# Moving the sparse-query projection tiles around the key transposition and the state updates of a gated linear attention

**Profiler page.** The page is one execution under the profiler, slowest core; times in us unless marked ns, Lnnn a source line. Parts: engine busy times, 40 slices in busy tenths (PEclk is TensorE's granted clock), DMA queues, the critical chain, the costliest instruction groups (busy, mean ns, idle before and its releaser), DMA issues. The chain is left out here.

```text
span 1827.1 us, 20751 instructions
## 1 busy us (share of the span) xinstructions
PE 1658.9 (91%) x7768; PEld 1305.4 (71%) x7768; DVE 927.3 (51%) x1446; ACT 490.9 (27%) x929; POOL 1001.2 (55%) x945
## 2 busy tenths in 40 slices
PE   4999999889889879999997989999798799999995
PEld 2778887666767657778886777666575588888884
DVE  7784652598763262234455823775455633132234
ACT  2211432223141121124443512433444420010011
POOL 2757753546617336758971455131373187677771
PEclk9999997989999979999999999999898899999997
DMA  9455421132212043334543642101121022222221
GB/s 359 150 191 200 149 72 67 58 141 91 92 47 93 1 143 116 121 108 170 185 159 142 230 127 70 47 24 47 46 93 69 24 92 94 105 101 93 92 70 46
DMA packets 32695, 197.55 MB, mean 108 GB/s; under 512 B 3735, under 2 KB 7591, under 8 KB 10964
## 3 DMA queue, kind: packets, MB, share of 16 engines
q1 hardware_dynamic: 26040, 179.57, 27.3%
q10 hardware_dynamic: 5836, 14.03, 2.3%
q0 software_dynamic: 720, 2.62, 0.4%
HBM read 190.90 MB, written 7.66 MB: 109 GB/s over the span
## 5 line engine op out<-in xcount | busy, mean ns | idle before, releaser
L2556 POOL TENSOR_TENSOR b_wlo<-b_raw,b_whi 128x512 fp32r<-128x512 f32 x516 | 697.3, 1358 | 70.0 <-ACT b_whi L1541 34.5
L2550 POOL TENSOR_SCALAR b_whi<-b_raw 128x512 fp32r<-128x512 f32 x420 | 309.4, 737 | 720.2 <-PE ps L444 539.2
L442 PE MATMUL ps<-b_hhi,b_whi 128*128 128x512 f32 (+1 forms) x1112 | 448.9, 404 | 25.7 <-POOL b_wlo L2556 9.4
L443 PE MATMUL ps<-b_hlo,b_whi 128*128 128x512 f32 (+1 forms) x1112 | 439.7, 395 | 0.0
L444 PE MATMUL ps<-b_hhi,b_wlo 128*128 128x512 f32 (+1 forms) x1112 | 439.4, 395 | 0.0
L442 PEld LDWEIGHTS ps<-b_hhi,b_whi 128*128 128x128 f32 x1112 | 213.8, 192 | 89.1 <-issue 37.7
L444 PEld LDWEIGHTS ps<-b_hhi,b_wlo 128*128 128x128 f32 x1112 | 213.6, 192 | 45.7
L443 PEld LDWEIGHTS ps<-b_hlo,b_whi 128*128 128x128 f32 x1112 | 214.0, 192 | 43.6 <-issue 1.2
L442 PE MATMUL ps<-b_ahi,b_whi 128*128 128x512 f32 x432 | 177.8, 411 | 10.9 <-DVE b_alo L1747 4.2
L444 PE MATMUL ps<-b_ahi,b_wlo 128*128 128x512 f32 x432 | 171.7, 397 | 0.0
L443 PE MATMUL ps<-b_alo,b_whi 128*128 128x512 f32 x432 | 171.6, 397 | 0.0
(11 more groups left out here) (345 smaller groups left out, 2101.0 us busy)
## 6 DMA issues: line engine op xcount, KB each, us to landing
b_raw<-in_stream SPq DMA_DIRECT2D x165, 1024.0 KB, 4.8
bias_near<-bias_vectors ACTq DMA_DIRECT2D x1, 2298.0 KB
b_x<-in_xT SPq DMA_DIRECT2D x1, 2048.0 KB, 13.2
b_x<-in_xT ACTq DMA_DIRECT2D x1, 2048.0 KB, 8.0
h_tokens<-b_y ACTq DMA_DIRECT2D x1, 2048.0 KB, 11.7
b_arena<-in_cw ACTq DMA_DIRECT2D x1, 2048.0 KB, 7.3
out<-b_x SPq DMA_DIRECT2D x8, 256.0 KB, 2.0
bias_compressed<-bias_vectors ACTq DMA_DIRECT2D x1, 1024.0 KB
```

The costliest lines, as they stand in the source:

```text
L442: pe.matmul(o, ahi_, bhi_, start=start, stop=False)
L443: pe.matmul(o, ahi_, blo_, start=False, stop=False)
L2550: nc.gpsimd.tensor_scalar(whi[:, s, c], raw[:, r, c], 1.0, 1.0, ALU.mult, ALU.mult)\
L2556: nc.gpsimd.tensor_tensor(wlo[:, s, c], raw[:, r, c], whi[:, s, c].bitcast(F32), ALU.subtract)\
```

**Starting point.**

| | before |
|---|---|
| median of 3 runs | 1830.27 us (1823.82 to 1838.2) |
| the profiled execution, its own time | 1828.94 us |
| its span in the trace | 1827.1 us |
| PE busy | 1658.9 us, 91% |
| DVE busy | 927.3 us, 51% |
| ACT busy | 490.9 us, 27% |
| POOL busy | 1001.2 us, 55% |

**Reference program.**

```python
def step(state, inp):                      # gated linear attention (GLA), per chunk of tokens
    qc, kc, vc, gc = inp
    b = jnp.cumsum(gc, axis=2)
    b_last = b[:, :, -1:, :]
    o_inter = jnp.einsum('bhtd,bhde->bhte', qc * jnp.exp(b), state)
    ...
    attn = jnp.einsum('bhtd,bhsd,bhtsd->bhts', qc, kc, decay)
    o = o_inter + jnp.einsum('bhts,bhse->bhte', attn, vc)
    new_state = (jnp.exp(b_last[:, :, 0, :])[..., None] * state
                 + jnp.einsum('bhsd,bhse->bhde', kc * jnp.exp(b_last - b), vc))
    return new_state, o

o_b = rms_norm(o_b, gla_norm_g) * jax.nn.silu(g_r...)        # branch b: y_b

q = rms_norm(d_q.reshape(bsz, s, DSA_HEADS, DSA_HDIM), dsa_qnorm_g)   # branch c: sparse attention
k = rms_norm(d_k.reshape(bsz, s, DSA_HEADS, DSA_HDIM), dsa_knorm_g)
y_c = dsa_attention(q, k, d_v..., d_iq..., d_ik, d_iw, rel_bias)      # top-k keys by an index score
```

**Modification.**

`dq` 2 and 3 now come ahead of the key transposition, `dq` 0 between it and the state updates, and `dq` 1 between those and the outputs `og`. No projection tile is left between `og` and `dk` 0; the sums of squares of heads 0 and 1 follow `dk` 0, those of heads 2 and 3 follow `dk` 1. The lists of banks are new, the two `dq` pieces of the weight stream change places, and ScalarE reads the `dq` tiles out at other points of its program. The products themselves are the same.

```diff
--- before.py
+++ after.py
@@ -665,15 +665,16 @@
             for m in range(4):
                 linear("gr", [m], KD, hhi, hlo, 0, "gla_r")
                 level(4 + m)
-            share_banks(main=[6, 7])
-            linear("dq", range(2), KD, hhi, hlo, 0, "dq_read")
-            share_banks(main=[0, 1, 2, 3, 4, 5])
+            share_banks(main=[6, 7, 0, 1, 2, 3, 4, 5])
+            linear("dq", range(2, 4), KD, hhi, hlo, 0, "dq_read")
             pe.wait_ge(sem("khat"), 1)
             for c in range(ST - 1):
                 o = open_bank(("khat", c), "ktok")
                 for a in range(2):
                     ins = pe.transpose(o[:, a * P:(a + 1) * P], ksc[:, a, c * P:(c + 1) * P], ident)
                 mark(ins, ("khat", c))
+            linear("dq", [0], KD, hhi, hlo, 0, "dq_read")
+            share_banks(main=[4, 5, 6, 7, 0, 1, 2])
             for c in range(ST - 1):
                 pe.wait_ge(sem("ktok"), c + 1)
                 o = open_bank(("upd", c), "state")
@@ -683,6 +684,8 @@
                     ins = pe.matmul(o[r, c0:c0 + P], ktok[:, c, c0 + 64 * (h % 2):c0 + 64 * (h % 2) + 64],
                                     vg[:, c, h * P:(h + 1) * P], start=True, stop=True)
                 mark(ins, ("upd", c))
+            linear("dq", [1], KD, hhi, hlo, 0, "dq_read")
+            share_banks(main=[0, 1, 2, 4])
             pe.wait_ge(sem("state"), 3)
             pe.wait_ge(sem("level_read"), 4 * LEVELS)
             for h in range(4):
@@ -705,17 +708,15 @@
                     mark(pe.matmul(o[:, 0:(T + 1) * P], iq[r, h // 2, T * P:(T + 1) * P], ik[r, 0:(T + 1) * P],
                                    start=True, stop=True), ("idx", T, h))
 
-            linear("dq", range(2, 4), KD, hhi, hlo, 0, "dq_read")
+            share_banks(main=[6, 5, 7, 0, 1, 2, 3, 4])
+            linear("dk", [0], KD, hhi, hlo, 0, "dk_read")
             for h in range(2):
                 norm_sum(("sum_og", h), 1)
-            share_banks(main=[6, 7])
-            linear("dk", [0], KD, hhi, hlo, 0, "dk_read")
-            share_banks(main=[0, 1, 2, 3, 4, 5])
+            share_banks(main=[3, 0, 1])
+            linear("dk", [1], KD, hhi, hlo, 0, "dk_read")
             for h in range(2, 4):
                 norm_sum(("sum_og", h), 1)
-            share_banks(main=[7, 6])
-            linear("dk", [1], KD, hhi, hlo, 0, "dk_read")
-            share_banks(main=[2, 3, 4, 5, 0, 1])
+            share_banks(main=[2, 4, 5, 7, 0, 1])
             index_products(1)
             linear("dk", [2], KD, hhi, hlo, 0, "dk_read")
             index_products(2)
@@ -1379,16 +1380,17 @@
             act.wait_ge(sem("khat"), 1)
             for c in range(ST - 1):
                 evacuate(("khat", c), ktok[:, c, :], "ktok", w=256)
+            for m in (2, 3):
+                evacuate(("dq", m), dq[:, m, :], "dq_read")
             for h in range(4):
                 evacuate(("og", h), og[:, h, :], "og_read")
             finished(act, ("og", 3))
             act.wait_ge(sem("og_read"), 4)
             squares_of(2, lambda k: og[:, k, :])
+            for m in range(2):
+                evacuate(("dq", m), dq[:, m, :], "dq_read")
+            squares_of(2, lambda k: og[:, 2 + k, :])
             for a in range(2):
-                for m in (2 * a, 2 * a + 1):
-                    evacuate(("dq", m), dq[:, m, :], "dq_read")
-                if a == 0:
-                    squares_of(2, lambda k: og[:, 2 + k, :])
                 for h in (2 * a, 2 * a + 1):
                     rstd_of(("sum_og", h), P, slot=h % 2)
                     hi_of("yb", h, ahi[:, 4 + h, :])
@@ -2665,7 +2667,8 @@
         parts[f"mod{n}"] = [moving_rows(z["w_mod"][:, n * 512:(n + 1) * 512])]
     parts["av"], parts["au"] = [moving_rows(a_v)], [moving_tiles(a_u)]
     parts["gr"] = [moving_tiles(gr)]
-    parts["dq"], parts["dk"], parts["dv"] = [moving_tiles(dq)], [moving_tiles(dk)], [moving_rows(dv)]
+    heads = moving_tiles(dq)
+    parts["dq"], parts["dk"], parts["dv"] = [heads[PIECE:], heads[:PIECE]], [moving_tiles(dk)], [moving_rows(dv)]
     for name, w in (("gqk", moving_tiles(np.concatenate([gq, gk], 1))), ("misc", moving_tiles(misc)),
                     ("gv", moving_rows(gv))):
         parts[name + "0"], parts[name + "1"] = [w[:PIECE]], [w[PIECE:]]
```

**Forecast.** TensorE is full but waits 11.0 us for VectorE's index scores, so when the sums of squares run counts. Terms summed to -1 us (likely) or -7 us; with some weight on the latter, 1828 us, range 1817 to 1837.

**Outcome.** Change in run time: -0.38%.

| | before | after |
|---|---|---|
| median of 15 runs each | 1824.97 us (1820.94 to 1838.2) | 1820.62 us (1812.59 to 1825.25) |
| the profiled execution, its own time | 1828.94 us | 1818.81 us |
| its span | 1827.1 us | 1816.9 us |
| PE busy | 1658.9 us | 1654.3 us |

The ratio over all executions is 0.9962, with a 95% interval of 0.9945 to 0.9978. On 1825 us that is 6.9 us less, with an interval of 4.0 to 10.0 us; the medians alone differ by 4.35 us. The spans of the two profiled executions differ by 10.2 us, but single executions of one kernel lie up to 25 us apart on one chip (of the kernel before, 23 on one chip ran from 1810.53 to 1833.21 us, and 13 on another from 1813.45 to 1838.41 us), so one pair of spans proves little. The place of the change is sharper: up to the first sums two traces of one kernel agree within 0.1 us, as the table behind the experiments shows.

The account below looks back on a forecast made before the run.

Parts of the forecast that it names:

- likely case: Linear attention's outputs: clock falls again midway, gaining some 2 us; first sums 1 to 2 us later; whole sum -1 us.
- the clock holds: Outputs stay at full clock: about 8 of 20 us return, first sums some 4 us earlier, sum -7 us; "some weight".
- a second short wait at the key transposition: TensorE around the key transposition: removed together with the 1.28 us wait for the last state update, about 2 us.
- The extra tile: Ahead of the first sums: five projection tiles from 283 us on instead of four, 5.5 us more.
- two reasons: Behind the sums: ScalarE skips two query-tile reads, 1.06 us; value projection needs no last index-product bank, little over 1 us.

**Why the prediction was right in its range and wrong in its likely case.**

The forecast was 1828 us in a range of 1817 to 1837 us, no change by 1%; measured were 1820.62 us against 1824.97 us before, 0.38% less by the ratio. The time lies in the range, and the gain is larger than the 1 us that the likely case gave. Some 5 us of the distance to 1828 us are no error of mechanism: the forecast started from 1830.27 us, the median of three executions of the kernel before, and the median of fifteen was 1824.97 us.

In what follows, the outputs are the linear attention's row of small products, the first sums are the sums of squares behind them that VectorE's work waits for, a dense tile is one projection tile, and the value projection is where TensorE then waits for VectorE's index scores. Places in the program are counted from the start of the last level products, which run just ahead of the change.

**The main cause of the shorter time is TensorE's clock.** In the kernel before, TensorE waits 1.28 us for VectorE's last state update, the granted clock then falls to 0.51, the 1.2 GHz level, at 300 us, and it stays there to 320 us; the outputs take 17.4 us and the first tile behind them runs slowly too. In the changed kernel a dense tile covers that wait, the clock reads 1.00 throughout, and the outputs take 10.85 us. With all four tiles put back ahead of the key transposition the wait (1.17 us) and the low clock (0.50) returned, and the first sums came 9.5 us later than in the changed kernel; the time was again that of the kernel before (ratio 1.0019, 0.9991 to 1.0048). With one dense tile alone put in front of the outputs of the kernel before, the clock held, and the value projection started 10.3 us earlier.

**The step that failed** was the likely case: that small products in a row lower the clock, so that it would fall again midway through the outputs, and only 2 us would come back. With the outputs made twice, a row of 21.8 us of small products without a wait left the clock at 1.00. With the wait covered by products that don't need the state, in the kernel before and with no tile moved, the clock held too. In this stage the clock fell in all three traces that have the wait and in none of the five that don't, so here it was the wait that cost the clock. Two limits remain. The kernel with the covered wait also has its products in another order, and no run put the old order of outputs straight behind the state updates without a wait. And a wait of this length doesn't always do it: in the sparse attention of the same trace TensorE waits 1.46 and 1.49 us among small products, and the clock stays at 1.00 (TensorE's timeline, then the window around it):

```profile
511.33 0.71 PE L796 MATMUL ps<-b_arena,b_x 128*128 128x128 f32 x4 [1.46 <-ACT b_arena L1289]
...
521.23 0.94 PE L796 MATMUL ps<-b_arena,b_x 128*128 128x128 f32 x6 [1.49 <-ACT b_arena L1289]
```

```profile
508.00:526.00 18.00, 13.27 (x71) 8.32 (x70) 17.45 (x45) 9.95 (x25) 0.00 (x0) 1.00 0.00 0
```

What sets these waits apart stays open. The Trainium skill, in "TensorE: Matmul & The Clock Gate", section "A second HAM failure mode: psum-queue depth-cycling", tells of a kernel whose TensorE idles briefly and often between groups of products, so that the clock swings between its two levels. In the trace of the kernel before a single wait of 1.28 us was enough once, and the waits of 1.46 and 1.49 us were not.

The case that the prediction gave as the less likely, "the clock holds", is the one that came: it put the first sums some 4 us earlier and the sum at 7 us. Measured: the sums 5.0 us earlier, the time 6.9 us less (4.0 to 10.0). The prediction also counted a second short wait at the key transposition, for about 2 us with the first; the trace of the kernel before shows 0.1 us between transposition and updates, so the two waits were 1.4 us.

**The extra tile** ahead of the sums of squares was sized at 5.5 us, and that was right. With one dense tile ahead of the outputs and no other change the sums come 38.1 us behind the last level products, in the changed kernel 43.4 us: 5.3 us. The order of the change thus costs; the clock pays for it. It costs less at the value projection (82.9 or 83.7 us against 81.3 us). The prediction gave two reasons, about 2 us together: ScalarE no longer reads two query tiles between the halves of the normalisation, and the projection no longer needs the bank of the last index product. From the first sums to VectorE's first index row now pass 19.8 us instead of 21.5 us, and from there to the projection 19.6 or 20.5 us instead of 21.6 us. No run took the two apart.

**Part of that was given back.** The value projection starts at 362.83 us, while VectorE still has the last index row ahead of it at 363.54 us. But the next stop, the two modulation products, depends on VectorE's own chain: TensorE waits there 1.53 us in one trace and 4.08 us in the other, where it had waited 0.53 and 0.76 us, and the clock falls behind that wait (0.52 and 0.50 over the next 5 us). VectorE's timeline and TensorE's timeline in the changed kernel:

```profile
361.87 0.75 DVE L1969 TENSOR_SCALAR b_x<-ps,b_small 128x512 f32<-128x512 f32 x1
363.54 0.75 DVE L1969 TENSOR_SCALAR b_x<-ps,b_small 128x512 f32<-128x512 f32 x1
```

```profile
402.36 1.74 PE L580 MATMUL ps<-b_con,b_x 128*128 128x1 f32 x8 [1.53 <-DVE b_x L1806]
```

The second trace of the changed kernel, and the kernel before, at the same place:

```profile
407.61 1.86 PE L580 MATMUL ps<-b_con,b_x 128*128 128x1 f32 x8 [4.08 <-DVE b_x L1806]
```

```profile
409.38 1.05 PE L580 MATMUL ps<-b_con,b_x 128*128 128x1 f32 x8 [0.53 <-DVE b_x L1804]
```

**A new wait that costs nothing.** TensorE now reaches the second group of index products early, waits 3.3 us for VectorE, and runs at 0.50 behind it; yet VectorE's timeline shows no wait from 343 to 375 us, and TensorE still waits 6.25 us for it afterwards, so this slow stretch lies inside a wait. A window of the changed kernel:

```profile
345.00:350.00 5.00, 5.00 (x12) 3.02 (x11) 4.69 (x10) 1.58 (x3) 0.00 (x0) 0.50 0.52 192
```

**What stays open.** Counted to the sparse attention's first logits, the change gains 8.2 us in one trace and 5.8 us in the other. That agrees with the ratio's 4.0 to 10.0 us. With the one dense tile alone the stage gains 9.2 us in its one trace, but the time's ratio of 0.9991 (0.9966 to 1.0016) allows at most 6.2 us. Behind this stage single executions differ much: in two traces of the kernel before, 1317.6 and 1307.5 us pass from the first logits to the last product for a norm. What differs is the clock. Over 23 executions of the kernel before on one chip, the fastest (1810.53 us) had a mean granted clock of 0.961 over its span and the slowest (1833.21 us) 0.946. The twelve executions with the one dense tile had 0.952 on average, those 23 had 0.951, although 20 us at half the clock were gone from the stage, which by an estimate from these numbers is worth some 0.005. So the clock was lower somewhere else in them; whether by chance or because of the earlier start was not settled.

**What to carry to other kernels.**

A wait of one microsecond on TensorE can cost ten, if the clock falls behind it: read the granted clock in the windows that follow a wait, not the wait's length alone, since not every such wait does this. Cover such a wait with work that doesn't depend on it, and look for that work inside the same stage first: ordering the outputs' own products around the wait brought the value projection 15.6 us earlier, 5 us of it because the reordered outputs run shorter; moving four dense tiles brought it 8.7 and 7.9 us earlier. The times (ratios of 0.9944 and 0.9962, each to the kernel before on its own chip) have intervals that overlap. Then follow the gain to the next meeting with another engine; here VectorE took part of it back.

**What the runs showed of the hardware that was not expected.**

A row of 21.8 us of small products ran at the full clock from end to end, while a stretch of small products with a wait of 1.28 us in it lost the clock for 20 us.

Once lost, the clock did not come back during the outputs, though TensorE's rows show no idle time: in the kernel before it fell at 300 us, the outputs ran at 0.50 for 15 us more, and it rose between 320 and 321 us, 5 us into the first dense tile behind them. With all four tiles ahead of the transposition it rose some 2.5 us into that tile. So a short wait was dear here because of what came behind it.

The same wait can keep the clock in one execution and lose it in another: a wait of 1.99 us for ScalarE, with the same work around it, was followed by 0.50 in one trace of the kernel before and by 1.00 in the other, a difference of 3.2 us.

The order of small products matters at the same clock. The same 56 instructions took 10.85 us where products over 128 rows and over 64 rows alternate (0.19 us each), and 5.7 us where all of one kind come first (3.84 us for 32, 1.93 us for 24), both at a granted clock of 1.00. The Trainium skill, in "TensorEngine Tiling (Array Packing)", section "Key Properties", says that a change of the tiling mode drains the engine. These two runs agree with that, with 5.2 us more for the row in which the two kinds alternate, though no run isolated the drain.
